# Three weight units side by side at the opening of a sub-layer, in a float32 encoder trunk on one core

**Trace summary.** One profiled execution on the slowest core, in us unless ns is written; L12 is line 12 of the kernel. 1 busy time (PEld: TensorE's weight loads), 2 busy tenths in 40 slices (PEclk: granted clock), 3 DMA queues, 4 the chain that ended last, 5 costly groups with the idle time before them and its releaser, 6 DMA issues.

```text
span 2806.7 us, 43744 instructions
## 1 busy us (share of the span) xinstructions
PE 2759.0 (98%) x18765; PEld 2571.8 (92%) x18765; DVE 1484.9 (53%) x2022; ACT 1053.0 (38%) x1554; POOL 103.5 (4%) x120
## 2 busy tenths in 40 slices
PE   8999999998999999999999999999989999999999
PEld 8999999997998899999989999999969988999998
DVE  6555326747554465552375552267575445655523
ACT  4333324326443343332243332243264434333322
POOL 0000000001100100000000000000001001000000
PEclk9999999999999999999999999999999999999999
DMA  4222322222333222232222223222223322322322
GB/s 123 83 85 86 88 85 62 69 73 77 98 106 98 61 76 82 82 90 87 76 72 82 82 86 93 70 76 61 71 71 116 99 86 61 90 82 82 93 83 75
DMA packets 422227, 233.05 MB, mean 83 GB/s; under 512 B 7172, under 2 KB 416552, under 8 KB 422088
## 3 DMA queue, kind: packets, MB, share of 16 engines
q1 hardware_dynamic: 416672, 213.21, 26.1%
q0 software_dynamic: 5184, 17.71, 2.0%
q10 hardware_dynamic: 232, 0.08, 0.0%
HBM read 219.44 MB, written 11.54 MB: 82 GB/s over the span
## 4 chain that ended last, share of the span: by engine, by line
PE 92%; DVE 5%; ACT 1%; DMA 1%; issue 1%; SPq 0%; DVEq 0%; ACTq 0%
PE PS L459 36%; PE PS L445 20%; PE PS L461 18%; PE PS L432 5%; PE PS L882 2%; PE PS L419 2%; PE PS L946 1%; PE PS L657 1%; PE PS L973 1%; DVE h_two L1550 1%; DVE at_w L1965 1%; DVE y_two L1604 1%; DVE x L1612 1%; DMA raw<-in_w_out_dram 1%; PE PS L797 1%; DVE w_lo L1542 1%
## 5 line engine op out<-in xcount | busy, mean ns | idle before, releaser
L459 PE MATMUL PS<-h_two,w_hi 128*128 128x288 f32 (+2 forms) x4032 | 923.6, 337 | 0.7 <-DVE w_lo L1542 0.7
L1542 DVE TENSOR_TENSOR w_lo<-raw,w_hi 128x1024 fp32r<-128x1024 f32 (+1 forms) x356 | 468.9, 1317 | 637.7 <-ACT w_hi L1078 635.0
L1078 ACT ACTIVATE w_hi<-raw 128x1024 fp32r<-128x1024 f32 (+1 forms) x356 | 396.4, 1114 | 573.1 <-DMA raw<-in_ffn_down_dram 268.5
L459 PEld LDWEIGHTS PS<-h_two,w_hi 128*128 128x128 f32 x4032 | 605.7, 188 | 1.3 <-issue 0.9
L461 PE MATMUL PS<-h_two,w_lo 128*128 128x288 f32 x2688 | 571.7, 294 | 0.0
L461 PEld LDWEIGHTS PS<-h_two,w_lo 128*128 128x128 f32 x2688 | 471.7, 188 | 58.5
L459 PE MATMUL PS<-a_two,w_hi 128*128 128x288 f32 (+2 forms) x1848 | 422.8, 337 | 0.0
L445 PE MATMUL PS<-h_two,w_hi 128*128 128x288 f32 x2048 | 382.3, 300 | 0.0
L445 PEld LDWEIGHTS PS<-h_two,w_hi 128*128 128x128 f32 x2048 | 305.2, 189 | 4.9 <-issue 2.3
L459 PEld LDWEIGHTS PS<-a_two,w_hi 128*128 128x128 f32 x1848 | 277.6, 188 | 0.0
L461 PE MATMUL PS<-a_two,w_lo 128*128 128x288 f32 x1232 | 261.8, 294 | 0.0
(11 more groups left out here) (362 smaller groups left out, 3312.1 us busy)
## 6 DMA issues: line engine op xcount, KB each, us to landing
raw<-in_ffn_gu_dram SPq DMA_DIRECT2D x176, 512.0 KB, 3.8
raw<-in_ffn_down_dram SPq DMA_DIRECT2D x64, 704.0 KB, 4.6
raw<-in_w_in_dram SPq DMA_DIRECT2D x52, 512.0 KB, 3.8
raw<-in_w_out_dram SPq DMA_DIRECT2D x16, 512.0 KB, 4.1
raw<-in_w_mk_dram SPq DMA_DIRECT2D x16, 512.0 KB, 4.2
raw<-in_w_mv_dram SPq DMA_DIRECT2D x16, 512.0 KB, 4.1
raw<-in_w_mq_dram SPq DMA_DIRECT2D x16, 512.0 KB, 4.1
raw<-in_w_mo_dram SPq DMA_DIRECT2D x16, 512.0 KB, 4.1
```

Source lines behind the costliest of these rows:

```text
L459: mm(PW[slot][:, j, 0:c1 - c0], wt(ws)(0, k), row[:, c0:c1], start=begin, stop=end and j == 2, skip_group_check=True)
L1078: A(whi(c % NW, slice(0, words)), rawu(c % NW, slice(0, words)), ACT.Copy).then_inc(whi_r, 1)
L1542: TT(wlo(c % NW, w_), rawu(c % NW, w_), f32(whi(c % NW, w_)), ALU.subtract).then_inc(wlo_r, 1)
```

**Old kernel.**

| what | value |
|---|---|
| profiled execution, its time | 2808.46 us |
| its span | 2806.7 us |
| PE busy | 2759.0 us (98%) |
| DVE busy | 1484.9 us (53%) |
| ACT busy | 1053.0 us (38%) |
| chain that ended last | PE 92%, DVE 5%, ACT 1%, DMA 1%, issue 1% |
| PE L432 h_two,w_hi (openings), idle before | 13.2 us, 10.9 of it for DVE h_two L1550 |
| ACT w_hi L1078 / DVE w_lo L1542, mean of one | 1114 ns / 1317 ns |
| ACT sg L1168, ACT a_two L1176, mean of one | 686 ns, 686 ns |
| DVE a_two L1681, mean of one | 758 ns |

**Computes.**

```python
for l in range(DEPTH):                                   # DEPTH = 2, D_MODEL = 1024, D_FF = 2816
    h = rmsnorm(x, norm_pre[l, 0])
    x = x + 0.5 * rmsnorm(swiglu(h, ffn1_gu[l], ffn1_down[l]), norm_post[l, 0])
    h = rmsnorm(x, norm_pre[l, 1])
    parts = jnp.split(h @ w_in[l], IN_OFFSETS, axis=-1)  # attention, convolution, recurrence
    ...
    x = x + rmsnorm(mix @ w_out[l], norm_post[l, 1])
    h = rmsnorm(x, norm_pre[l, 2])
    x = x + rmsnorm(memory_attention(h, mem_k[l], mem_v[l], w_mq[l], w_mo[l]), norm_post[l, 2])
    h = rmsnorm(x, norm_pre[l, 3])
    x = x + 0.5 * rmsnorm(swiglu(h, ffn2_gu[l], ffn2_down[l]), norm_post[l, 3])
```

**Change tried.** The third unit of an opening is multiplied inside it. In the first half the second unit's pieces start before the last piece of the first unit. In the second half, units one, two (one piece behind) and the high weights of unit three (on its first half of tokens) go side by side; then come the high weights of unit three on the second half and its low weights, into the PSUM tile `PX[1]`. The fourth unit takes all its high weights first and waits for its low weights only then. ScalarE splits unit three's high weights earlier (after piece 7, not 15), copies out units one and two and then splits the fourth unit's weights ahead of the second half's root; VectorE does the low part of it ahead of its own half of that root. The last tile of `y` is scaled by ScalarE, and VectorE scales `y` two pieces at a time.

```diff
+            def wide_unit_high_first(u, slot, ws, two, whole):
+
+                pe.wait_ge(whi_r, u + (1 - whole))
+                for k in range(KD):
+                    row = two[:, k, :, :].rearrange("p a t -> p (a t)")
+                    for j, (c0, c1) in enumerate(WIDE):
+                        mm(PW[slot][:, j, 0:c1 - c0], wt(ws)(0, k), row[:, c0:c1], start=(k == 0), stop=(k == KD - 1 and j == 2), skip_group_check=True)
+                pe.wait_ge(wlo_r, u + (1 - whole))
+                for k in range(KD):
+                    for j in range(2):
+                        m = mm(PW[slot][:, j, 0:HT], wt(ws)(1, k), two[:, k, 0, HALF[j]], start=False, stop=(k == KD - 1), skip_group_check=True)
+                m.then_inc(unit_d, 1)
...
+            def unit_high_first(u, slot, ws):
+
+                pe.wait_ge(whi_r, u + 1 - whole_before(u))
+                for b in range(2):
+                    for k in range(KD):
+                        for h in range(2):
+                            mm(PL[slot][:, h, 0:HT], wt(ws)(0, k), (h_hi, h_lo)[b][:, k, HALF[h]], start=(b == 0 and k == 0), stop=False)
+                pe.wait_ge(wlo_r, u + 1 - whole_before(u))
+                for k in range(KD):
+                    for h in range(2):
+                        m = mm(PL[slot][:, h, 0:HT], wt(ws)(1, k), h_hi[:, k, HALF[h]], start=False, stop=(k == KD - 1))
+                m.then_inc(unit_d, 1)
+
...
                 pe.wait_ge(tile_e, t - 1)
+
+                def second(h, k):
+
+                    if k == 0:
+                        if h == 0:
+                            pe.wait_ge(half_e, pn)
+                            pe.wait_ge(wlo_r, a + 2 - whole_before(a))
+                        else:
+                            pe.wait_ge(tile_e, t)
+                    return pieces((a + 1) % NW, 1, h, k, h_hi, h_lo, 0, k == 0, k == KD - 1)
+
+                def third(h, k):
+
+                    if h == 0 and k == 0:
+                        pe.wait_ge(whi_r, a + 3 - whole_before(a))
+                    for b in range(2):
+                        mm(PX[1][:, h, 0:HT], wt((a + 2) % NW)(0, k), (h_hi, h_lo)[b][:, k, HALF[h]], start=(b == 0 and k == 0), stop=False)
+
                 for h in range(2):
+                    lead = (6, 1)[h]
                     for k in range(KD):
                         m = pieces(a % NW, 0, h, k, h_hi, h_lo, 0, k == 0, k == KD - 1, gate=upto(pn, h, k))
                         if h == 1 and k == KD - 1:
@@ -530,15 +578,25 @@
                             post_sum(pn - 1, 1)
                         if h == 0:
                             pre_sum(pn, h, k)
-                    if h == 0:
-                        pe.wait_ge(half_e, pn)
-                        pe.wait_ge(wlo_r, a + 2 - whole_before(a))
-                    else:
-                        pe.wait_ge(tile_e, t)
-                    for k in range(KD):
-                        m = pieces((a + 1) % NW, 1, h, k, h_hi, h_lo, 0, k == 0, k == KD - 1)
+                        if h == 0 and k == lead:
+                            for j in range(k):
+                                second(h, j)
+                        elif k >= lead:
+                            second(h, k - 1)
+                        if h:
+                            third(0, k)
+                    m = second(h, KD - 1)
                     if h == 1:
                         m.then_inc(unit_d, 1)
+                for k in range(KD):
+                    third(1, k)
+                pe.wait_ge(wlo_r, a + 3 - whole_before(a))
+                for k in range(KD):
+                    if k == 5:
+                        pre_sum_second(pn)
+                    for h in range(2):
+                        m = mm(PX[1][:, h, 0:HT], wt((a + 2) % NW)(1, k), h_hi[:, k, HALF[h]], start=False, stop=(k == KD - 1))
+                m.then_inc(unit_d, 1)
...
-                sums = {1: lambda: pre_sum_second(pn) if pn else first_sums()}
-                for n in range(6):
+                for n in range(1 if pn else 0, 6):
                     pe.wait_ge(tile_e, t + 1 + n)
-                    wide_unit(a + 2 + n, n % 2, (a + 2 + n) % NW, h_two, whole_before(a), middle=sums if n == 0 else None)
+                    if pn and n == 1:
+                        wide_unit_high_first(a + 3, 1, (a + 3) % NW, h_two, whole_before(a))
+                        continue
+                    wide_unit(a + 2 + n, n % 2, (a + 2 + n) % NW, h_two, whole_before(a), middle={1: first_sums} if n == 0 else None)
                 with pe.Fori(0, (2 * KF - 2) // 6 - 1) as r:
...
-                for m in range(2, NHG):
+                for m in range(3, NHG):
                     pe.wait_ge(tile_e, t + m - 1)
-                    unit(a + m, m % 2, (a + m) % NW, h_hi, h_lo, middle={1: lambda: pre_sum_second(pn)} if m == 2 else None)
+                    if m == 3:
+                        unit_high_first(a + m, m % 2, (a + m) % NW)
+                        continue
+                    unit(a + m, m % 2, (a + m) % NW, h_hi, h_lo)
...
+            def last_b(pn, t, e):
+
+                square_b(pn, e)
+                act.wait_ge(tile_e, t + KD - 1)
+                A(y[:, KD - 1, HALF[1]], PL[1][:, 1, 0:HT], ACT.Copy, scale=gpost(pn // 4, pn % 4, KD - 1)).then_inc(tile_e, 1)
...
+                    if n == 1 and pn:
+                        act.wait_ge(unit_d, a + 3)
+                        A(halves(gt[:, :]), PX[1][:, :, 0:HT], ACT.Copy).then_inc(tile_e, 1)
+                    elif n:
                         act.wait_ge(unit_d, turn * 6 + (a + 2 * n + 1))
                         keep_part(sq[:, 0, :], 0)
-                    else:
+                    elif pn == 0:
...
-                    3: lambda: square_b(pn, e), 4: lambda: upcoming(e + 1), 5: lambda: post_root(pn, 1),
-                    9: lambda: pre_root(pn + 1, 0), 15: lambda: upcoming(e + 2),
-                    16: lambda: (raw_tile(proj[:, IN_PLACE[0], :] if pu == "F1" else sg, e, 0), pre_root(pn + 1, 1))})
+                    3: lambda: last_b(pn, tile_base(l, pd), e), 4: lambda: upcoming(e + 1), 5: lambda: post_root(pn, 1),
+                    7: lambda: upcoming(e + 2), 9: lambda: pre_root(pn + 1, 0),
+                    16: lambda: (raw_tile(proj[:, IN_PLACE[0], :] if pu == "F1" else sg, e, 0),
+                                 raw_tile(proj[:, IN_PLACE[1], :] if pu == "F1" else ut, e + 1, 1),
+                                 upcoming(e + 3), pre_root(pn + 1, 1))})
 
...
-            def update(pn, weight, beside):
-
-                def scaled(h, k):
-                    TT(y[:, k, HALF[h]], y[:, k, HALF[h]], rinv[:, HALF[h]], ALU.mult).then_inc(y_r, 1)
+            def update(pn, weight, beside, other=None):
+
+                def scaled(h, k, n):
+                    root = rinv[:, HALF[h]].rearrange("p (o t) -> p o t", o=1)
+                    TT(y[:, k:k + n, HALF[h]], y[:, k:k + n, HALF[h]], root.broadcast_to([P, n, HT]), ALU.mult).then_inc(y_r, 1)
 
                 for h in range(2):
-                    scaled(h, 0)
+                    scaled(h, 0, 1)
                     for k in range(KD):
-                        if k + 1 < KD:
-                            scaled(h, k + 1)
-                        v.wait_ge(y_r, 2 * KD * pn + KD * h + k + 1)
+                        if k + 1 == KD - 1 and h == 1 and other:
+                            v.wait_ge(tile_e, other)
+                        if k % 2 == 0:
+                            scaled(h, k + 1, min(2, KD - 1 - k))
+                        v.wait_ge(y_r, 2 * YG * pn + YG * h + (k + 1) // 2 + 1)
                         STT(x[:, k, HALF[h]], y[:, k, HALF[h]], weight, x[:, k, HALF[h]], ALU.mult, ALU.add).then_inc(x_r, 1)
...
+                    elif pn:
+                        v.wait_ge(tile_e, t + 2)
+                        link(TT(ut[:, :], ut[:, :], rinv[:, :], ALU.mult))
...
-                update(pn, 0.5, {4: lambda: last_y(pn, 1), 6: lambda: upcoming(e + 1), 7: lambda: post_root(pn, 1)})
+                update(pn, 0.5, {5: lambda: upcoming(e + 1), 7: lambda: post_root(pn, 1)}, other=tile_base(l, pd) + KD)
                 upcoming(e + 2)
                 add_second(pn + 1)
                 pre_root(pn + 1, 0)
+                upcoming(e + 3)
                 pre_root(pn + 1, 1)
...
-                    if m == 0:
-                        v.wait_ge(tile_e, tile_base(l, "IN") + 1)
+                    if m < 2:
+                        v.wait_ge(tile_e, tile_base(l, "IN") + m + 1)
                         TT(proj[:, place_, :], proj[:, place_, :], rinv[:, :], ALU.mult)
                     else:
                         v.wait_ge(unit_d, a + m + 1)
-                        STT(halves(proj[:, place_, :]), PL[m % 2][:, :, 0:HT], 0.125 if Q0 <= place_ < Q0 + 4 else 1.0, halves(rinv[:, :]),
+                        STT(halves(proj[:, place_, :]), (PX[1] if m == 2 else PL[m % 2])[:, :, 0:HT], 0.125 if Q0 <= place_ < Q0 + 4 else 1.0, halves(rinv[:, :]),
```

(40 more changed lines are left out.)

**Estimate beforehand.** TensorE was taken to set the time nearly everywhere. About 16 us of waits and clock loss, less about 2 us staying, gave about 14 us; less 4.5 us given back, about 10 us: 2799 us, range 2793 to 2806 us.

**Effect.** Change in run time: -0.6%.

The changed kernel takes 2792.25 us (median of 5 runs, 2788.27 to 2794.22) against 2808.77 us before: 16.5 us less, a ratio of 0.994 with a 95% interval of 0.9925 to 0.9956.

What follows compares the result with a forecast made beforehand.

Steps and rivals of the forecast that it cites:

- the size of the waits: Second half of the five openings: TensorE's waits for pieces of h add up to 10.9 us and were expected to vanish.
- The mechanism: Second half of an opening: TensorE eats a piece in 0.40 us, VectorE makes one every 1.17 us; other units' matmuls fill the waits.
- The rest that stays: First half of F2's openings: some waits stay, about 2 us, leaving about 14 us of the 16 us.
- The clock term: Three openings, behind the waits: granted clock about 0.78 over some 8 us, about 1.7 us lost in each, most expected back.
- What was given back: Three feed-forward openings: fifth unit's low weights need 7.8 us against 6.3 us of the fourth unit; 1.5 us each, 4.5 us.
- The fourth unit's transfer: End of unit one: transfer starts later, about 4 us landing plus 1.1 us split against about 5 us of work; just fits.
- the slower outcome: Each opening: fourth and fifth units both wait about 4 us, clock falling; about 2,818 us; chance 0.05 for slower by over 0.3%.
- eight matmuls beside each piece: Second half of an opening: units one to three give 1.06 us of multiplying beside each piece, so waits vanish.

**Why the gain was forecast and its size missed.**

**The main cause.** TensorE was starved in the second half of each opening: it used a piece of h (128 of its 1024 rows, for one half of the tokens) in 0.40 us, and VectorE made one every 1.17 us. The change lets it multiply the weights of other units (a unit is 128 output columns) meanwhile. With the units of the second half put one after the other again, and all else of the change kept, the kernel took 2810.75 us, against 2792.25 us with the change and 2808.77 us before it. That the update was shortened on VectorE is not the cause: with the old update and TensorE's new order the kernel took 2789.45 us. From an opening's first matmul to its fourth unit's, the five openings take 147.7 us before and 127.3 us after, 20.4 us less. Of that, 4.3 us come off before the second half begins (0.4 us in each opening of IN and F1, 1.5 us in each of F2), where the second unit now starts earlier; that part was not put back by itself, and with the second half alone put back it does not show in the time.

**The step that failed: the size of the waits.** The mechanism was right, but the kernel became 16.5 us faster where about 10 us were forecast. The forecast took 10.9 us of waits from the list of waits and 5.1 us of clock loss, 16 us, let 2 us of waits stay, and so had 14 us removed, 8.9 us of them waits. Removed were the 20.4 us up to the fourth unit, 16.4 us of them waits by the working below. The rest that stays was nearly right, by the same list (2.1 us for VectorE's pieces). The list of waits was too short a measure of what the waits cost. The opening of IN in the second layer shows it, because no clock loss is mixed into it: from its first matmul to the fourth unit's, before the change,

```profile
1829.98:1857.69 27.71, 25.81 (x167) 23.12 (x166) 25.15 (x52) 17.28 (x36) 2.18 (x3) 1.00 0.21 60
```

and the same work, the same 167 matmul records, without a wait of PE in the kernel with the new order and the old update:

```profile
1817.69:1841.62 23.93, 23.93 (x167) 22.87 (x166) 21.92 (x47) 16.83 (x36) 2.19 (x3) 1.00 0.25 69
```

27.71 less 23.93 is 3.78 us lost to waiting; not busy in the first stretch are 27.71 less 25.81, 1.90 us. Half of the loss was counted as busy. The starts of F1's matmuls before the change show how (start, duration, [idle before]):

```profile
1415.32 0.54 PE L432 MATMUL PS<-h_two,w_hi 128*128 128x288 f32 x2 [0.49 <-DVE h_two L1550]
1415.69 0.29 PE L432 MATMUL PS<-h_two,w_lo 128*128 128x288 f32 x1
1416.48 0.54 PE L432 MATMUL PS<-h_two,w_hi 128*128 128x288 f32 x2 [0.50 <-DVE h_two L1550]
1416.86 0.29 PE L432 MATMUL PS<-h_two,w_lo 128*128 128x288 f32 x1
1417.28 0.54 PE L432 MATMUL PS<-h_two,w_hi 128*128 128x288 f32 x2
1417.66 0.29 PE L432 MATMUL PS<-h_two,w_lo 128*128 128x288 f32 x1
1417.97 0.54 PE L432 MATMUL PS<-h_two,w_hi 128*128 128x288 f32 x2
1418.35 0.30 PE L432 MATMUL PS<-h_two,w_lo 128*128 128x288 f32 x1
1418.48 0.43 PE L432 MATMUL PS<-h_two,w_hi 128*128 128x288 f32 x2
```

From 1415.32 to 1416.48 a piece takes 1.16 us, where three matmuls at their pace of 0.133 us take 0.40: 0.76 us lost, 0.50 of it listed as a wait. From 1416.48 to 1417.28 it is 0.80, and then 0.69 us: 0.40 and 0.29 us lost with no wait listed. TensorE counts as busy for 0.67 us of each, so its busy time shows only 0.13 and 0.02 us of that loss. The rows give two reasons. A matmul lasts 0.29 us but the next may start 0.13 us after it, so the last one before a wait covers 0.16 us of the wait. And the two matmuls that open a piece after a wait last 0.54 us together, where at pace they last 0.43 us (the last row), so 0.11 us more go at the restart.

The clock term was right in its direction (0.78 and 0.79 in three stretches became 1.00) and too large: length times what is missing to 1.00 is not what was lost. From the piece behind the first wait of about 0.5 us to the first matmul of unit three, F1 at full clock needs 6.10 us (1415.32 to 1421.42). F2 of the first layer, where the clock fell, needs 7.62 us, and IN of the first layer 7.07 us:

```profile
1421.42 0.69 PE L459 MATMUL PS<-h_two,w_hi 128*128 128x288 f32 x3
...
988.44 0.54 PE L432 MATMUL PS<-h_two,w_hi 128*128 128x288 f32 x2 [0.50 <-DVE h_two L1550]
...
996.06 0.69 PE L459 MATMUL PS<-h_two,w_hi 128*128 128x288 f32 x3
...
450.53 0.54 PE L432 MATMUL PS<-h_two,w_hi 128*128 128x288 f32 x2 [0.50 <-DVE h_two L1550]
...
457.60 0.43 PE L445 MATMUL PS<-h_two,w_hi 128*128 128x288 f32 x2
```

F2 of the second layer needs 7.62 us too (2381.15 to 2388.77). That is 1.52, 0.97 and 1.52 us, 4.0 us in place of 5.1. Over the five openings 20.4 us came off: 8.4 us of listed waits (10.9 to 2.5, with 0.4 us for ScalarE's pieces), 4.0 us of clock, and 8.0 us, the remainder, that the list of waits had not shown. That remainder is the main error of the forecast.

The Trainium skill, on the page "Perfetto Trace Analysis", in the note at its head, calls matmul busy time a bad metric for how close a kernel is to its limit, because matmuls are pipelined; the trace agrees, with 25.81 us busy for 23.93 us of work. On the Trainium skill's page "TensorE: Matmul & The Clock Gate", the section "Step-by-step: what each phase is for" lets the drain of one matmul overlap the fill of the next, and the section "Single matmul latency" gives (398 + N) / 2.4 ns for one bf16 matmul alone at full clock; by that an estimate for 288 columns is 286 ns, and the rows, with float32 operands and modelled ends, have 290.

**What was given back.** The forecast was that TensorE waits 1.5 us in each of three feed-forward openings, because the fifth unit's low weights come at the end of a chain of ScalarE and VectorE that takes 7.8 us against 6.3 us of the fourth unit. The list of waits has 0.87, 1.10 and 0.96 us; from start to start the fifth unit came 1.06, 1.23 and 1.15 us later behind the fourth than before the change, 3.4 us in all. The chain in F1 after the change:

```profile
1419.70 4.36 PE L459 MATMUL PS<-h_two,w_hi 128*128 128x288 f32 x24
1420.09 1.28 ACT L1225 ACT_TABLE_LOAD   x1
...
1422.65 0.69 ACT L1240 ACTIVATE sg<-gt 128x576 f32<-128x576 f32 x1 [1.28 <-DVE gt L1747]
...
1424.23 0.69 ACT L1248 ACTIVATE a_two<-ut 128x576 fp32r<-128x576 f32 x1 [0.90 <-DVE ut L1765]
1424.82 1.04 ACT L1141 ACTIVATE w_hi<-raw 128x1024 fp32r<-128x1024 f32 x1
...
1425.90 1.23 DVE L1619 TENSOR_TENSOR w_lo<-raw,w_hi 128x1024 fp32r<-128x1024 f32 x1 [0.19 <-ACT w_hi L1141]
...
1427.27 0.76 PE L488 MATMUL PS<-h_two,w_hi 128*128 128x288 f32 x3 [1.10 <-DVE w_lo L1619]
```

From the fourth unit's start to the fifth's are 7.57 us. The chain was the right one; the term was 4.5 us and measured 3.4. The fourth unit's transfer fits, as forecast: no row has TensorE waiting for its high weights. So the slower outcome that I had named, waits of about 4 us at the fourth and at the fifth unit of each opening, did not come about. Both errors point the same way: 6.4 us too little removed and 1.1 us too much given back are the 7.5 us between the 9.5 us that the forecast's terms give and the 17.0 us that the starts show.

**A reason that was only half right.** I argued that eight matmuls beside each piece (1.06 us) are needed to match VectorE's 1.17 us. With units one and two alone side by side, six matmuls or 0.80 us a piece, the kernel took 2795.31 us and kept 13.5 of the 16.5 us. My reading, which no run tries by itself, is that TensorE enters the second half behind VectorE's lead and so needs less work beside each piece. What is shown is that most of the starving ends with the second unit; the third unit's high weights bring 5.7 us by the starts in the five openings; the 3 us in time are within the spread of the runs.

**The clock fell behind the waits.** With the units of the second half one after the other, TensorE comes to the second half earlier than before the change (0.4 us in IN and F1, 1.5 us in F2) and spends 11.1 to 12.2 us on its units one and two, against 9.2 to 10.7 us before. The granted clock there averaged 0.74 to 0.86 in all five openings, over stretches of 9 to 14 us; before the change it fell in three. In the changed kernel and in the three others that put units side by side it stayed at 1.00 in every opening. Why it fell in IN of the first layer and not in IN of the second, with nearly the same waits, no run here settles.

**The rest of the two profiles.** Their spans differ by 20.6 us, 3.6 more than the openings explain. From the fourth unit of IN to the first sum of squares of the memory attention, a stretch of which the change alters little but the order inside the fourth unit, the two layers take 306.75 and 306.38 us before and 305.16 and 303.46 us after, 4.5 us less; TensorE's waits there for the attention's `at_w` (made by VectorE) are 14.0 us before and 12.2 us after. In the four other kernels with the change or most of it the stretch takes 304.9 to 306.6 us. I take it for the difference between executions (2788.27 to 2794.22 us after the change); it was not tried by itself.

**What to carry to other kernels.**

Where TensorE eats pieces faster than another engine makes them, let it keep other ready work, and put that work between the pieces, not behind them; one further unit took most of the gain here, a second one the rest. Size such a gain by start-to-start time against the pace of the same matmuls where nothing waits, and not by the recorded idle time, which held half of it in a stretch at full clock. Take what the clock costs from the starts too: length times missing clock gave 5.1 us, where 4.0 were lost. And check the next weights' chain behind the moved work: it gave back 3.4 of 20.4 us.

**What the runs showed of the hardware that was not expected.**

The feed-forward loop runs at one of two paces, whatever the kernel. In F1 before the change ScalarE's gate steps, two units apart, stand 12.68 us apart, after it 12.58 us:

```profile
1507.28 0.69 ACT L1168 ACTIVATE sg<-gt 128x576 f32<-128x576 f32 x1 [1.62 <-DVE gt L1660]
1519.96 0.69 ACT L1168 ACTIVATE sg<-gt 128x576 f32<-128x576 f32 x1 [1.62 <-DVE gt L1660]
```

```profile
1511.63 0.68 ACT L1240 ACTIVATE sg<-gt 128x576 f32<-128x576 f32 x1 [1.61 <-DVE gt L1744]
1524.21 0.69 ACT L1240 ACTIVATE sg<-gt 128x576 f32<-128x576 f32 x1 [1.62 <-DVE gt L1744]
```

In F2 of the first layer it is the changed kernel that has the longer pace (1034.36 to 1047.05 us, 12.69 us). Of the 24 feed-forward stages in the six profiled kernels 17 keep the shorter pace and 7 the longer one, and the stage differs from kernel to kernel. About 0.1 us a pair over some 19 pairs is 2 us a layer, either way, at a granted clock of 1.00; the runs do not show its cause. It cancels between these two profiles, but it is more than half of an opening's gain (3.1 us in F1), so a comparison by stages has to look at the openings themselves.
